# Attention in a fused encoder layer: the values product of a group of four heads in two parts instead of four, and the sums of squares on GpSimd

**Profile.** How to read it: one execution, slowest core, us unless ns; L and a number is a source line. 1 busy time by engine, 2 the same in 40 slices (tenths; PEclk the granted TensorE clock), 3 DMA queues, 4 the chain that set the end, 5 groups by cost and what they waited for, 6 DMA issues and landing times.

```text
span 2748.1 us, 40274 instructions
## 1 busy us (share of the span) xinstructions
PE 2529.6 (92%) x13039; PEld 1117.0 (41%) x13040; DVE 1521.4 (55%) x2493; ACT 1316.6 (48%) x1618; POOL 921.2 (34%) x1002
## 2 busy tenths in 40 slices
PE   7999999989999999899889989899899999999980
PEld 2345444544554455455433333233333333333320
DVE  4567446779998588787743433333333333332438
ACT  2354254367776311111136556456566566565645
POOL 3001100100000123233445555456455555554533
PEclk9999999999999999999899999999999999999995
DMA  9530110041111412221268799897787788989849
GB/s 355 195 129 27 47 31 16 8 185 36 36 36 59 151 54 62 92 78 58 74 217 256 212 289 287 244 301 208 239 257 213 224 265 253 280 261 289 256 92 367
DMA packets 185917, 462.83 MB, mean 168 GB/s; under 512 B 21612, under 2 KB 46382, under 8 KB 184142
## 3 DMA queue, kind: packets, MB, share of 16 engines
q1 hardware_dynamic: 140990, 329.19, 34.6%
q0 software_dynamic: 44832, 132.39, 19.5%
HBM read 367.01 MB, written 99.22 MB: 170 GB/s over the span
## 4 chain that ended last, share of the span: by engine, by line
PE 50%; DMA 7%; DVE 5%; issue 2%; POOL 1%; SPq 1%; ACT 0%; DVEq 0%; ACTq 0%; POOLq 0%
PE mx_pH L1319 24%; PE mx_pU L1340 11%; DMA ring<-in_w_exp_in 4%; PE mx_pA L1956 3%; PE mx_pL L1956 3%; PE mx_pH L1981 2%; PE mx_pU L2018 2%; PE mx_pB L1298 1%; PE mx_pB L1989 1%; DMA s_acc<-mx_wso,ex_sidx 1%; DVE ring L1437 1%; DVE ring L1432 1%; DMA qT<-in_w_exp_out 1%; PE mx_pU L1966 1%; PE mx_pA L1993 1%
## 5 line engine op out<-in xcount | busy, mean ns | idle before, releaser
L1319 PE MATMUL mx_pH<-ring,mx_wsi 128*64 x1776 | 811.8, 600 | 42.9 <-DVE mx_h L1232 42.2
L1116 POOL DMA_INDIRECT kT<-s_u,ex_gidx x444 | 452.6, 1019 | 136.9 <-issue 135.0
L1319 PEld LDWEIGHTS mx_pH<-ring,mx_wsi 128*64 128x64 f32 x1776 | 242.0, 139 | 497.0 <-issue 496.8
L1320 PE MATMUL mx_pH<-v,mx_wsi 128*64 128x512 f32 x888 | 412.6, 609 | 0.0
L1340 PE MATMUL mx_pU<-qT,mx_hT 128*64 x896 | 402.8, 592 | 2.3 <-ACT mx_hT L1196 2.3
L1341 PE MATMUL mx_pU<-mx_mrow,mx_hT 128*64 128x512 f32 x896 | 402.8, 592 | 0.0
L1320 PE MATMUL mx_pH<-mx_ln,mx_wsi 128*64 128x512 f32 x888 | 399.2, 592 | 0.0
L1228 DVE STREAM_TRANSPOSE mx_wsi<-kT 128x1024 f32<-128x1024 f32 x112 | 139.2, 1243 | 363.4 <-DMA kT<-s_u,ex_gidx 363.2
L1180 ACT ACTIVATE mx_mrow<-qT 128x2048 f32 x111 | 212.0, 1910 | 149.6 <-PE mx_pU L1341 134.4
L1176 ACT ACTIVATE v<-ring 128x1024 f32 x222 | 222.3, 1048 | 116.7 <-SPq L1082 65.0
L1139 POOL DMA_INDIRECT s_acc<-mx_wso,ex_sidx x112 | 182.9, 1633 | 187.7 <-DVE mx_wso L1255 125.8
(11 more groups left out here) (332 smaller groups left out, 4066.2 us busy)
## 6 DMA issues: line engine op xcount, KB each, us to landing
ring<-in_w_exp_in SPq DMA_DIRECT2D x64, 2048.0 KB
qT<-in_w_exp_out SPq DMA_DIRECT2D x64, 1024.0 KB
fr_wq<-in_w_ada SPq DMA_DIRECT2D x32, 512.0 KB, 5.8
s_acc<-s_acc SPq DMA_DIRECT2D x17, 512.0 KB, 4.1
fr_wf<-in_w_in SPq DMA_DIRECT2D x16, 512.0 KB, 5.8
s_u<-v SPq DMA_DIRECT2D x16, 512.0 KB, 2.6
ring<-s_acc SPq DMA_DIRECT2D x16, 512.0 KB, 14.4
y<-ring SPq DMA_DIRECT2D x16, 512.0 KB, 12.3
```

The lines of the kernel that those rows point to most:

```text
L1116: nc.gpsimd.indirect_dma_start(xg[:, u, g, :], None, u2_q, bass.IndirectOffsetOnAxis(ap=gidx[:, u, g:g + 1].bitcast(U32), axis=0)).then_in ...
L1319: nc.tensor.matmul(pH[low, :], xT[:, u, k, low], wi[:, bass.ds(slot, 1), k, :].rearrange("p a f -> p (a f)"), start=(k == 0), stop=(k == K ...
L1320: m = nc.tensor.matmul(pH[high, :], xT[:, u, k, high], own_in(k, k + 1), start=(k == 0), stop=(k == KD - 1))
```

**Timings so far.**

| | before |
|---|---|
| time, median of 3 runs | 2742.68 us (2739.33 to 2749.34) |
| the profiled execution's own time | 2749.92 us |
| its span | 2748.1 us |
| transposes of attention, L970 (TensorE), first and last start | 559.2 us and 918.6 us |
| stretch 650 to 700 us: busy TensorE, VectorE, ScalarE, GpSimd | 49.35, 46.63, 36.99, 0.00 us |
| stretch 850 to 900 us: the same | 48.24, 40.97, 33.82, 0.00 us |
| granted TensorE clock in either stretch | 1.00 of full speed |
| `at_lsum` on VectorE, L925, mean of one | 1055 ns |
| idle time of TensorE ahead of the transposes L970, until ScalarE's exponential L832 | 62.7 us in all, 118 times |
| step that begins at 829.95 us: normalisation (VectorE L898), maximum (L875), exponential (ScalarE L832) start | 830.05, 830.40, 831.84 us |
| step in which TensorE also turns row sums (L995), from 833.19 us | to 836.13 us, 2.94 us |

**Reference program.**

```python
def one_block(qblk):                       # 128 queries
    s = jnp.einsum('bkgqd,bksd->bkgqs', qblk, kt, preferred_element_type=jnp.float32) * scale
    p = jax.nn.softmax(s, axis=-1).astype(vt.dtype)
    return jnp.einsum('bkgqs,bksd->bkgqd', p, vt)
...
def rms_norm(x, g):
    y = xf * lax.rsqrt(jnp.mean(jnp.square(xf), axis=-1, keepdims=True) + EPS) * g.astype(jnp.float32)
...
merged = jnp.concatenate([rms_norm(att, p['attn_out_g']), rms_norm(lru, p['lru_out_g'])], axis=-1)
return merged @ p['w_out']
```

**Patch.** The values product of a group of four heads, 16 matmuls over eight blocks of keys, was spread over four steps, two blocks of keys (four matmuls) in each. Now it is done in two parts of four blocks (eight matmuls) each, at the odd steps; the even steps have none. The order inside a step is the same, and the last part still ends in the fourth step. The two sums over four pieces, each one reduction on VectorE, become two additions each on GpSimd: pieces 0 and 1 plus pieces 2 and 3 in place, then the sum of the two that are left.

```diff
         block = ctx.enter_context(nc.Block())
         END = HEADS + NQ + 1
 
@@ -822,6 +822,29 @@
             for t in range(NT, NT + 3):
                 sp.dma_start(acc_d[(t - 1) * P + T:t * P + T, :], acc_d[T:T + P, :]).then_inc(cleared, 16)
             sp.wait_ge(cleared, 16 * (NT + 1))
+
+        @block.gpsimd
+        def _(pool):
+            added = 0
+            for n in range(END):
+                t = recurrence_tile(n, 1)
+                if t is not None:
+                    pool.wait_ge(lsq_ready, t + 1)
+                    nc.gpsimd.tensor_tensor(lsq[:, 0:2, :], lsq[:, 0:2, :], lsq[:, 2:4, :], ALU.add).then_inc(pairs_added, 1)
+                    added += 1
+                    pool.wait_ge(pairs_added, added)
+                    if t:
+                        pool.wait_ge(ssl_mm, t)
+                    nc.gpsimd.tensor_tensor(lsum[:], lsq[:, 0, :], lsq[:, 1, :], ALU.add).then_inc(lsum_ready, 1)
+                t = is_tile(n, 14)
+                if t is not None:
+                    pool.wait_ge(asq_ready, t + 1)
+                    nc.gpsimd.tensor_tensor(asq[:, 0:2, :], asq[:, 0:2, :], asq[:, 2:4, :], ALU.add).then_inc(pairs_added, 1)
+                    added += 1
+                    pool.wait_ge(pairs_added, added)
+                    if t:
+                        pool.wait_ge(ssa_mm, t)
+                    nc.gpsimd.tensor_tensor(asum[:], asq[:, 0, :], asq[:, 1, :], ALU.add).then_inc(asum_ready, 1)
 
         @block.scalar
         def _(act):
@@ -917,18 +940,6 @@
                 m = is_group(n, 3)
                 if m is not None:
                     row_sums(m)
-                t = recurrence_tile(n, 1)
-                if t is not None:
-                    dve.wait_ge(lsq_ready, t + 1)
-                    if t:
-                        dve.wait_ge(ssl_mm, t)
-                    nc.vector.tensor_reduce(lsum[:], lsq[:].rearrange("p i q -> p q i"), AX.X, ALU.add).then_inc(lsum_ready, 1)
-                t = is_tile(n, 14)
-                if t is not None:
-                    dve.wait_ge(asq_ready, t + 1)
-                    if t:
-                        dve.wait_ge(ssa_mm, t)
-                    nc.vector.tensor_reduce(asum[:], asq[:].rearrange("p i q -> p q i"), AX.X, ALU.add).then_inc(asum_ready, 1)
                 t = is_tile(n, 18)
                 if t is not None and t < 2 * GQ:
                     fold(t)
@@ -980,11 +991,11 @@
                         pe.wait_ge(att_ready, m)
                 heads, _ = tile_cols(m)
                 b = m // 2 // KT
-                for k in (2 * part, 2 * part + 1):
+                for k in range(part * KT // 2, (part + 1) * KT // 2):
                     for g in range(NKV):
                         i = nc.tensor.matmul(pO[g * HD:(g + 1) * HD, heads, :], v[:, b * KT + k, g * HD:(g + 1) * HD],
                                              pT[:, m % 2, k, 2 * g:2 * g + 2, :], start=(k == 0), stop=(k == KT - 1))
-                if part == 3:
+                if part == 1:
                     i.then_inc(av_mm, 1)
 
             def row_sums(m):
@@ -1008,8 +1019,8 @@
                     transposes(n)
                 if n + 2 < HEADS:
                     scores(n + 2)
-                if 0 <= n // GQ - 1 < GROUPS:
-                    values(n // GQ - 1, n % GQ)
+                if n % 2 and 0 <= n // GQ - 1 < GROUPS:
+                    values(n // GQ - 1, n % GQ // 2)
                 m = is_group(n, 5)
                 if m is not None:
                     row_sums(m)
```

More of the change, by code:

```diff
@@ L771, in attention @@
         asq_ready, asum_ready, ssa_mm = sem("asq_ready"), sem("asum_ready"), sem("ssa_mm")
-        var_ready, steps, cleared = sem("var_ready"), sem("dve_steps"), sem("cleared")
+        var_ready, steps, cleared, pairs_added = sem("var_ready"), sem("dve_steps"), sem("cleared"), sem("pairs_added")
         block = ctx.enter_context(nc.Block())
```

**Estimate beforehand.** Attention was taken as bound nearly equally by TensorE's work and a loop through ScalarE, 2.59 us a plain step each; 2.05 us for each of 31 groups (+63 us), less 3 us for VectorE, gave 2802 us, range 2780 to 2815 us.

**Effect.** Change in run time: +2.0%.

The changed kernel takes 2803.4 us, median of 4 runs (2795.0 to 2807.61), against 2746.01 us (2739.33 to 2750.12) for four runs of the kernel before that were compared with it: ratio 1.0203, 95% interval 1.0181 to 1.0225. It is slower by 57 us, inside the predicted 2780 to 2815 us.

A forecast was written before the change was run, and what follows sets the result against it.

The forecast's parts named there:

- The even steps: Attention steps without values product: TensorE is through after 1.56 us, but the step still lasts 2.59 us.
- the loop: In attention, transposes, ScalarE's copy, next head's exponential, next transposes: 2.59 us a plain step, nearly equal to TensorE's own work.
- The step with the normalisation: Attention steps that open with the normalisation: keep 3.24 us because exponential and maximum wait for the same values.
- The odd steps: Attention steps with two values parts: 1.56 + 2 x 1.03 = 3.62 us, and 3.97 us where row sums are turned.
- The sums on VectorE: 32 reductions of 1.05 us move to GpSimd; VectorE delays a step now and then in attention's first three quarters: -3 us.
- The way to no loss: Odd head's exponential is ready in time, even step shrinks to 1.56 us, pair 5.2 us, about 2740 us; within 0.5% 0.06.

**Why the prediction was right.**

**The main cause.** The kernel is 57 us slower because the values product was gathered in the odd steps while the even steps could not get shorter. An odd step grew from 2.94 to 3.81 us (with row sums) and from 2.58 to 3.43 us; an even step stayed at 2.59 us, or 3.25 us with the normalisation. With the values product alone in two parts the kernel took 2799.26 us and had the same 13.08 us for four heads; with the sums alone on GpSimd it took 2751.21 us and had the 11.35 us of the kernel before.

**The even steps don't shrink.** The prediction said that the loop (transposes, copy 0.75 us later, exponential 0.49 us after it, its 1.20 us, 0.15 us to the next transposes) holds an even step at 2.59 us though TensorE is through after 1.56 us. Right: 2.59 us in the trace after, with 0.96 us of idle TensorE until ScalarE's exponential. That the loop is the cause, and not TensorE, the runs show by opening it: with the normalisation moved behind the maximum and the exponential taken ahead of the copy on ScalarE, the even steps fell to 2.30 and 1.62 us and the changed kernel to 2747.83 us, though its matmuls were untouched. The same interchange of exponential and copy in the kernel before made it slower, 2767.51 us: there TensorE fills a plain step, which could fall only to 2.57 us, and the copy behind the exponential held up the step with the normalisation, 3.79 us instead of 3.24 us in every other cycle. The Trainium skill says in "PSUM — Partial Sum Buffer", section "Engine vs sequencer instructions", that the queue of ScalarE is strictly first in, first out. The traces agree: the exponential started after the copy in one order of the program (891.48 us after 890.99 us) and ahead of it in the other (868.59 us before 869.79 us), and the step length followed.

**The step with the normalisation keeps its length.** It was put at 3.24 us and is 3.25 us. Moving the normalisation behind the maximum took it to 2.58 us and the kernel from 2803.4 to 2781.63 us. So 3.25 us was the order of work on VectorE (normalisation, maximum, then ScalarE's exponential), not the matmuls. The prediction gave as the reason that exponential and maximum wait for the same values; what this run shows is that the maximum stood behind the normalisation, and the exponential behind the maximum.

**The odd steps: right in kind, too large.** The prediction added two values parts at 1.03 us each and came to 3.62 and 3.97 us. Measured are 3.43 and 3.81 us: from the start of the doubled part to the next transposes is 1.88 us (894.38 to 896.26 us), so that the second four matmuls cost 0.85 us and not 1.03. By these two lengths about 0.18 us of a part goes by once, however long the part is. This term made the forecast for attention 63 us where 53.5 us were measured.

**The sums on VectorE: no gain, not 3 us.** The prediction gave 3 us back for a less loaded VectorE. With the sums alone on GpSimd four steps took 11.35 us as before, and the kernel was not faster (2751.21 against 2745.6 us). Eight times in attention VectorE does lengthen a step (2.79 us where it folds a row of weights), but the next one is then 3.03 us instead of 3.24 us, and the pair is unchanged; only whole cycles added up show that.

**The closeness of the number is in part luck.** The forecast of 2802 us lies 1.4 us from the measured 2803.4 us. Of the two misses one put attention 10 us too high and the other took 3 us too much off. The rest was made up by the base and by what attention doesn't show: the sum started from the 2742.68 us of three runs, while four runs gave 2746.01 us, and the 57 us between the medians are 4 us more than the 53.5 us of attention, which is less than the spread of the runs.

**The way to no loss did not come.** The prediction named as the strongest one that even steps shrink to 1.56 us because the exponential is ready in time. In the program order of ScalarE it can't be, and 1.62 us was reached only when that order was changed.

**What to carry to other kernels.**

In a chain of steps with program-ordered engines a step lasts as long as the slower of the full engine's own work and the loop through the others; if the two are close, moving work between steps makes the longer ones longer and leaves the shorter ones where the loop holds them. Before bunching work, work out both lengths for each kind of step from start times, and look for what would let the loop run ahead under the long step. Judge a load taken off an engine by whole cycles, since a step that it delays may be made up by the next.

**What the runs showed of the hardware.**

- Eight values matmuls in one run take 1.88 us until the next transposes can start, four take 1.03 us: by these lengths a run costs about 0.18 us beside 0.21 us a matmul. In the kernel before with the exponential ahead of the copy, a part of four took 1.01 us in its shortest steps, which makes the cost of a run 0.14 us; so it is an estimate of 0.14 to 0.18 us. Two parts in place of four then spare TensorE about 0.3 us in a group. That is hidden in the changed kernel. With the loop opened four heads took 11.17 us, 0.18 us under the kernel before; that difference also holds somewhat longer waits of TensorE in the even steps (0.74 and 0.06 us over its own 1.56 us, against 0.65 us in the kernel before), so that it is not the saving itself.
- In the changed kernel GpSimd's additions ran beside VectorE without lengthening its instructions. The copy out of `pX` has 683, 692 and 693 ns as shortest, median and longest of 128, though 16 of the copies overlap an addition; the small product after the maximum has 158, 159 and 163 ns (159, 160 and 164 ns before), but there it never started within an addition. With the normalisation late and the exponential ahead of the copy it did, and it waited: 16 of its 128 instances took 0.57 to 0.65 us instead of 0.16 us. Each of them started 0.09 to 0.17 us after GpSimd's first addition and ended within 0.03 us of its end, as here:

```profile
699.24 0.73 POOL L833 TENSOR_TENSOR at_lsq<-at_lsq 128x256 f32<-128x256 f32 x1 [6.76 <-ACT at_lsq L884]
...
699.40 0.59 DVE L899 TENSOR_TENSOR at_nm<-at_top,head_rms 128x1 f32<-128x1 f32 x1
```

  The Trainium skill says in "SBUF — State Buffer", section "🔬 SBUF: two separate sides", that GpSimd and VectorE share a pair of ports under an exclusive lock for a whole instruction, which VectorE wants in a two-port mode, or with two inputs in SBUF against a GpSimd operation that reads SBUF. The trace agrees: the small product has two inputs in SBUF and lost 0.41 to 0.49 us, while the copy, whose one input is in PSUM, lost nothing. The delay cost no step here; the odd step that holds it stayed at 3.80 to 3.81 us, TensorE's own work.
- With the loop opened the margin on VectorE is used up: one 1.28 us operation then lengthens a step by 0.85 us, where in the kernel before it lengthened one by 0.20 us and the next was shorter by as much.
